# Hybrid attention and Mamba-2 block: state products in three fp32r passes, with smaller rotation tables and a split decay product

## The chip, the cores and the metric

One core of a Trainium2 chip runs the whole program. The metric is the device time of one execution in microseconds. Five engines matter: PE (TensorE, matrix products), DVE (VectorE), ACT (ScalarE), POOL (GpSimd) and SP, whose queue issues the transfers. They run side by side and wait for each other on counters (semaphores), each working through its own instructions in order.

## What is computed

One residual block on 512 tokens of width 1024, all in fp32. A combined input projection gives q, k, v, a gate z, the inputs xBC of a state-space branch, its step sizes dt and two merge gates. Branch A is windowed attention, branch B a chunked state-space scan; both are projected, gated, merged and projected again, and a feed-forward part follows. The change touches branch B:

```python
xdt = x * dt[..., None]
y_diag = jnp.einsum('bgjcls,bcsgjp->bclgjp', cb[:, :, None] * lmat, xdt)
decay_states = jnp.transpose(jnp.exp(a_cs[..., -1:] - a_cs), (0, 3, 4, 1, 2))
states = jnp.einsum('bcsgn,bcsgjp->bcgjpn', bm, xdt * decay_states[..., None])
...
y_off = jnp.einsum('bclgn,cbgjpn->bclgjp', cm, prev)
y_off = y_off * jnp.transpose(jnp.exp(a_cs), (0, 3, 4, 1, 2))[..., None]
```

There are 4 groups of 8 heads of width 64, with a state of 128. The kernel works in chunks of 128 tokens.

## The kernel before

The dense projections are computed in three passes. ACT rounds a weight block to fp32r (`hi`, L535), DVE makes the rest (`lo`, L974), and PE adds rounded x rounded, rounded x rest of the activations, rest x rounded (`features`, L1476 to L1478; `half_features`, L1675 to L1677). Two block buffers take turns, counted by `hi_done`, `lo_done` and `blk_done`.

The attention and state-space work of a group (G = 0 to 3) lies between its projections, in a loop over four token tiles t. For each tile PE runs, in order: the scores (L1800), for t < 3 the 24 matmuls of the next z block (`z_tile`), the state product (L1811, one fp32 product of 512 columns, into bank 7), the turned probabilities (`turn_p`, L1621), for t > 0 the product with the carried state (`from_state`, L1604), the diagonal product (`diagonal`, L1604) and the weighted values (L1640). In the fourth tile the z block and the state product are absent, and parts of the next group's first projection stand between these pieces.

The helpers run in written order too. For a tile:

- ACT: exponentials of the softmax (L759, L761), for t = 0 `tanh_gate(0)` (L772), the rounding of the next weight block (L535) and `skip_x(3)` (L650), then `tanh_gate(t + 1)` (L772), the copy of the turned probabilities to SBUF (L789, on which L1640 waits), the decay factors (`gains`, L638, in two halves around the copy L793 of the attention output), and their exponentials (L644).
- DVE: the maxima of the scores (`maximum`, L1223 to L1227), the masked factors (`masked_gains`, L1215, twice), xdt (`times_dt`, L1240; for t = 0 behind the maxima, for t = 1 behind `masked_gains`, for t = 2 and 3 at the end of the tile before), the division (`divide`, L1231 to L1233, on which `turn_p` waits), the gates (L1208), the rest of the weight block (L974), the scaling and adding of the state (L1261, L1266, L1273) and the sum of y (L1269).
- POOL: xdtd = xdt x decay (L485, on which the state product waits), then `c_dec` for the next tile (L497, one instruction of 128 x 1024, on which `from_state` waits through `grown`).
- SP: the transfers of weights, and the rows that `sums_bc` and `grow_bc` are spread from.

Ahead of the loop in each group ACT copies the turned B to `b_tok` (L619), and DVE masks C x B (L1197). In group 0 alone, the cosine and sine tables are repeated to 128 rows by DVE (L1038, L1040), turned by 8 transposes (L1685), copied by ACT and sent to DRAM in one transfer (L335), from which groups 1 to 3 load them.

## Time and profile before

| | |
|---|---|
| median of 3 runs | 1017.61 us (1017.61 to 1017.72) |
| the profiled execution | 1017.64 us, span 1015.9 us |
| PE busy | 1007.2 us, 99% |
| DVE, ACT, POOL busy | 638.2 us, 481.0 us, 115.9 us |

Matmul records overlap: each is pipelined with the next, so what a matmul costs is read from one start to the next, not from its length. An fp32 matmul shows as two records. A timeline row gives the start, the length, the engine, the line and the tensors, and in brackets the idle time of the engine before it. Rows that follow each other closely from one line are merged, with their number behind the x.

### The profile page before, as it was taken

How to read it: one execution, taken by the hardware profiler on the slowest of the kernel's cores; microseconds unless marked ns; L12 is line 12 of the kernel's file. 1: busy time of each engine (PE TensorE's matmuls, PEld its weight loads, DVE VectorE, ACT ScalarE, POOL GpSimd, SP SyncE). 2: the span in 40 equal slices, each digit the busy share in tenths (PEclk: the TensorE clock that was granted, in tenths of full speed). 3: DMA queues.
4: the chain of work that ended last, by engine and by line, in shares of the span. 5: the costliest groups of instructions: out<-in, count | busy, mean ns of one | idle time of the engine just before them, and what ended most of it. 6: DMA issues, size and time to landing. Idle time of an engine off the chain costs nothing.

```text
span 1015.9 us, 13424 instructions
## 1 busy us (share of the span) xinstructions
PE 1007.2 (99%) x5127; PEld 835.9 (82%) x5127; DVE 638.2 (63%) x853; ACT 481.0 (47%) x825; POOL 115.9 (11%) x172
## 2 busy tenths in 40 slices
PE   9999999999999999999999999999999999999997
PEld 8888788878878887888888888998888888888886
DVE  6798898889879888542322333776666666632114
ACT  6668757755865778232211232644344344331121
POOL 6023003300410320000000030200000000000001
PEclk9999999999999999999999999999999999999999
DMA  6433541435344232423233426233243343232312
GB/s 205 142 119 131 167 118 54 155 125 145 95 166 125 94 130 79 135 83 124 83 110 97 165 83 190 60 84 83 83 121 85 83 122 84 83 125 85 123 42 83
DMA packets 119226, 113.36 MB, mean 112 GB/s; under 512 B 13999, under 2 KB 108811, under 8 KB 119179
## 3 DMA queue, kind: packets, MB, share of 16 engines
q1 hardware_dynamic: 119179, 112.72, 35.5%
q8 instruction: 30, 0.49, 0.2%
q14 instruction: 17, 0.14, 0.0%
HBM read 109.94 MB, written 2.77 MB: 111 GB/s over the span
## 4 chain that ended last, share of the span: by engine, by line
PE 89%; DVE 4%; ACT 3%; POOL 1%; DMA 1%; issue 1%; SPq 1%; DVEq 0%; POOLq 0%; ACTq 0%
PE ps L1476 21%; PE ps L1478 20%; PE ps L1477 20%; PE ps L1485 5%; PE ps L1483 5%; PE ps L1484 5%; PE ps L1604 3%; PE ps L1675 2%; PE ps L1676 2%; PE ps L1677 2%; PE ps L1800 2%; DVE conv L1105 1%; PE ps L1811 1%; DVE wlo L974 1%; PE ps L1640 1%
## 5 line engine op out<-in xcount | busy, mean ns | idle before, releaser
L974 DVE TENSOR_TENSOR wlo<-raw,whi 128x2048 fp32r<-128x2048 f32 (+2 forms) x82 | 184.0, 2245 | 200.4 <-ACT whi L535 200.0
L1476 PE MATMUL ps<-uhi,whi 128*128 128x512 f32 x768 | 301.3, 392 | 0.0
L1478 PE MATMUL ps<-uhi,wlo 128*128 128x512 f32 x768 | 299.0, 389 | 0.0
L1477 PE MATMUL ps<-ulo,whi 128*128 128x512 f32 x768 | 298.9, 389 | 0.0
L535 ACT ACTIVATE whi<-raw 128x2048 fp32r<-128x2048 f32 (+2 forms) x82 | 153.8, 1877 | 167.1 <-PE ps L1485 93.0
L1478 PEld LDWEIGHTS ps<-uhi,wlo 128*128 128x128 f32 x768 | 144.2, 188 | 30.3
L1476 PEld LDWEIGHTS ps<-uhi,whi 128*128 128x128 f32 x768 | 144.2, 188 | 30.1 <-issue 0.8
L1477 PEld LDWEIGHTS ps<-ulo,whi 128*128 128x128 f32 x768 | 144.3, 188 | 29.1
L1405 DVE SCALAR_TENSOR_TENSOR yT<-ps,fpar,yT 128x511 f32<-128x511 f32 x88 | 65.7, 749 | 36.6 <-ACT yT L931 35.0
L931 ACT ACTIVATE yT<-ps,fpar 128x512 f32<-128x512 f32 x44 | 34.1, 780 | 97.8 <-DVE fpar L1400 68.0
L1476 PE MATMUL ps<-rhi,whi 128*128 128x512 f32 x192 | 74.8, 390 | 0.0
L1477 PE MATMUL ps<-rlo,whi 128*128 128x512 f32 x192 | 74.7, 389 | 0.0
L1478 PE MATMUL ps<-rhi,wlo 128*128 128x512 f32 x192 | 74.7, 389 | 0.0
L1483 PE MATMUL ps<-whi,rhi 128*128 128x512 f32 x176 | 68.5, 389 | 0.0
L1484 PE MATMUL ps<-whi,rlo 128*128 128x512 f32 x176 | 68.5, 389 | 0.0
L1485 PE MATMUL ps<-wlo,rhi 128*128 128x512 f32 x176 | 68.5, 389 | 0.0
L1105 DVE SCALAR_TENSOR_TENSOR conv<-ps,par,conv 128x511 f32<-128x511 f32 (+2 forms) x72 | 53.5, 744 | 6.7 <-ACT conv L610 4.9
L425 POOL TENSOR_SCALAR small<-small 128x1 f32<-128x1 f32 x15 | 3.2, 212 | 397.6 <-ACT oT L949 349.2
L638 ACT ACTIVATE decay_m<-sums_bc,sum_s 128x128 f32<-128x128 f32 x128 | 40.4, 390 | 12.1 <-PE ps L1604 12.0
L610 ACT ACTIVATE conv<-ps,par 128x512 f32<-128x512 f32 x24 | 18.7, 781 | 55.8 <-PE ps L1478 55.8
L1476 PEld LDWEIGHTS ps<-rhi,whi 128*128 128x128 f32 x192 | 36.0, 188 | 7.6 <-issue 0.2
L1478 PEld LDWEIGHTS ps<-rhi,wlo 128*128 128x128 f32 x192 | 36.0, 188 | 7.5
(270 smaller groups left out, 1432.5 us busy)
## 6 DMA issues: line engine op xcount, KB each, us to landing
raw<-in_w_in_dram SPq DMA_DIRECT2D x24, 1024.0 KB
raw<-in_w_up_dram SPq DMA_DIRECT2D x44, 512.0 KB
raw<-in_w_down_dram SPq DMA_DIRECT2D x11, 1024.0 KB
sums_bc<-sum_rows_scratch SPq DMA_DIRECT2D x16, 512.0 KB, 3.9
raw<-in_w_ssd_out_dram SPq DMA_DIRECT2D x8, 1024.0 KB
raw<-in_w_in_dram SPq DMA_DIRECT2D x15, 512.0 KB
grow_bc<-sum_rows_scratch SPq DMA_DIRECT2D x12, 512.0 KB, 5.8
raw<-in_w_attn_out_dram SPq DMA_DIRECT2D x4, 1024.0 KB
```

Source lines behind the costliest of these rows:

```text
L535: act.activation(whi[sl][:, 0:width] if into is None else into, raw[sl][:, 0:width], ACT.Copy).then_inc(s["hi_done"], 1)
L638: ins = act.activation(decay_m[:, h, :], sums_bc[:, h, :], ACT.Relu, scale=-1.0, bias=sum_s[:, t, at:at + 1])
L931: act.activation(work[:, v, :], bank(2 * q + v), ACT.Identity, scale=fpar[:, q, FTAPS - 1, v:v + 1], bias=fpar[:, q, FTAPS, v:v + 1]).then ...
L974: dve.tensor_tensor(wlo[sl][:, 0:width] if into is None else into, raw[sl][:, 0:width], h.bitcast(F32), ALU.subtract).then_inc(s["lo_done" ...
L1105: ins = dve.scalar_tensor_tensor(out=conv[:, f, sh:], in0=ps[:, 4 + f % 4, 0:S - sh], scalar=cw[:, k, at:at + 1], in1=conv[:, f, sh:], op0 ...
L1405: ins = dve.scalar_tensor_tensor(out=work[:, v, sh:], in0=ps[:, 2 * q + v, 0:S - sh], scalar=fpar[:, q, k, v:v + 1], in1=work[:, v, sh:], ...
L1476: pe.matmul(bank(b)[:, span], hi_[:, k, c], ah[:, span], start=first and k == ks[0], stop=False)
L1477: pe.matmul(bank(b)[:, span], hi_[:, k, c], al[:, span], start=False, stop=False)
L1478: ins = pe.matmul(bank(b)[:, span], lo_[:, k, c], ah[:, span], start=False, stop=last and k == ks[-1])
L1483: pe.matmul(o, ah, wh, start=first, stop=False)
L1484: pe.matmul(o, al, wh, start=False, stop=False)
L1485: return pe.matmul(o, ah, wl, start=False, stop=last)
```

## The change

The state product of a tile (t < 3) becomes three fp32r passes over `b_round`, `b_rest`, `xdtd_round` and `xdtd_rest`. ACT's copy of B writes `b_round` instead of `b_tok`. DVE makes `b_rest` once a group, between the last `silu` and the mask of C x B. ACT rounds xdtd once a tile, behind the exponentials for t = 0 and 1 and ahead of them for t = 2. POOL makes `xdtd_rest` behind that. The two rest buffers and the rounded one of xdtd share the memory of `qk_rot`.

Three more edits come with it. `c_dec` is computed in four instructions of a quarter each. The xdt of the second tile is made ahead of its maxima. The rotation tables are turned once (4 transposes into 96 rows) and repeated by six transfers to DRAM.

```diff
--- before.py
+++ after.py
@@ -100,12 +100,16 @@
         tri = sb("tri", [P, P], where=gctx)
         above_f = sb("above_f", [P, P], where=gctx)
         qkv_sb = sb("qkv_sb", [P, NT, QKV0], where=gctx)
+        with ExitStack() as tctx:
+            b_rest = sb("b_rest", [P, S], F32R, where=tctx)
+            xdtd_round = sb("xdtd_round", [P, XW], F32R, where=tctx)
+            xdtd_rest = sb("xdtd_rest", [P, XW], F32R, where=tctx)
         qk_rot = sb("qk_rot", [P, NT, QW + 2 * KW], where=gctx)
         rtmp = sb("rtmp", [P, QW + KW], where=gctx)
         va = sb("va", [P, NT + 1, HD], where=gctx)
         qB = sb("qB", [P, QH, S], where=gctx)
         kB = sb("kB", [P, S], where=gctx)
-        b_tok = sb("b_tok", [P, S], where=gctx)
+        b_round = sb("b_round", [P, S], F32R, where=gctx)
         xdt = sb("xdt", [P, XW], where=gctx)
 
         conv = sb("conv", [P, 6, S], where=gctx)
@@ -171,7 +175,7 @@
             "tab_rep", "tab_mm", "tab_sb", "tab_out", "tab_in", "swap_ok", "cos_ok", "v_raw", "vT_mm", "v_ok",
             "qkT_mm", "qkT_sb", "conv_mm", "tapped", "conv_ok", "tanhed", "silu_ok", "tok_mm", "tok_sb", "blocks_ok", "moved_act", "moved_pool",
             "rows_ok", "rows_out", "sums_in", "grow_in", "fell", "lexp", "grown", "skip_ok", "cb_mm", "cbm_ok", "s_mm", "smx", "sexp", "p_ok", "z_mm", "ztanh", "zg_ok",
-            "m_ok", "pT_mm", "pT_sb", "off_mm", "scaled", "y_mm", "y_done", "xdt_ok", "xdtd_ok", "st_mm", "st_ok", "gated", "squared", "sq_ok",
+            "m_ok", "pT_mm", "pT_sb", "off_mm", "scaled", "y_mm", "y_done", "xdt_ok", "xdtd_ok", "xdtd_hi", "xdtd_lo", "b_lo", "st_mm", "st_ok", "gated", "squared", "sq_ok",
             "norm_mm", "mean_ok", "means_out", "means_in", "root_ok", "roots_out", "roots_in", "yn_ok", "o_mm", "o_sb",
             "split_hi", "split_lo", "ga_mm", "ga_tanh", "at_mm", "at_ok", "gb_mm", "gb_tanh", "so_mm", "so_ok",
             "mg_hi", "mg_lo", "mg_lo2", "res_in", "out_mm", "d_sq", "d_rstd", "d_h", "h_sq", "h_rstd", "hn_ok", "hT_mm", "h_plain", "h_hi", "h_ok",
@@ -292,7 +296,7 @@
                 sp.dma_start(sums_bc[:, :, :].rearrange("p h l -> p (h l)"), sums_of(g, t)[0].partition_broadcast(P)).then_inc(s["sums_in"], 16)
 
             def spread_growth(g, t):
-                sp.wait_ge(s["grown"], g * (NT - 1) + t - 1)
+                sp.wait_ge(s["grown"], 4 * (g * (NT - 1) + t - 1))
                 sp.dma_start(grow_bc[:, :, :].rearrange("p h l -> p (h l)"), sums_of(g, t)[1].partition_broadcast(P)).then_inc(s["grow_in"], 16)
 
             def spread_roots(g):
@@ -331,9 +335,12 @@
                 put(n + 4, [(v[:, :, 0:P], rows_of(w_in, 0, KD, C_B + g * P, P)),
                             (v[:, :, P:2 * P], rows_of(w_in, 0, KD, C_C + g * P, P))])
                 if g == 0:
-                    sp.wait_ge(s["tab_sb"], 2)
-                    sp.dma_start(tab_scr, x_tok[:, 0:2, :]).then_inc(s["tab_out"], 16)
-                    sp.wait_ge(s["tab_out"], 16)
+                    sp.wait_ge(s["tab_sb"], 1)
+                    for b in range(4):
+                        sp.dma_start(tab_scr[HALF * b:HALF * (b + 1), 0, :], x_tok[0:HALF, 0, :]).then_inc(s["tab_out"], 16)
+                    for b in range(2):
+                        sp.dma_start(tab_scr[HD * b:HD * (b + 1), 1, :], x_tok[HALF:HALF + HD, 0, :]).then_inc(s["tab_out"], 16)
+                    sp.wait_ge(s["tab_out"], 16 * 6)
                 if g:
                     spread_roots(g - 1)
                 for r in range(2):
@@ -471,7 +478,7 @@
                 if G:
                     root_y(G - 1)
                 pool.wait_ge(s["blocks_ok"], 4 * (G + 1))
-                pool.wait_ge(s["tab_out"], 16)
+                pool.wait_ge(s["tab_out"], 16 * 6)
                 for i, j in POOL_MOVES:
                     to, of = block_move(i, j)
                     pool.tensor_copy(to, of).then_inc(s["moved_pool"], 1)
@@ -484,6 +491,8 @@
                     pool.wait_ge(s["xdt_ok"], T + 1)
                     pool.tensor_tensor(view(xdtd), view(xdt), dec[:, 0, t, group_heads(G)].unsqueeze(2).to_broadcast([P, SH, HD]),
                                        ALU.mult).then_inc(s["xdtd_ok"], 1)
+                    pool.wait_ge(s["xdtd_hi"], G * (NT - 1) + t + 1)
+                    pool.tensor_tensor(xdtd_rest[:, :], xdtd[:, :], xdtd_round[:, :].bitcast(F32), ALU.subtract).then_inc(s["xdtd_lo"], 1)
                     pool.wait_ge(s["grow_in"], 16 * (G * (NT - 1) + t + 1))
                     pool.wait_ge(s["silu_ok"], G * 6 + 6)
                     if t:
@@ -491,12 +500,13 @@
                         pool.wait_ge(s["xdt_ok"], T + 2)
                     else:
                         pool.wait_ge(s["y_mm"], T)
-                        pool.wait_ge(s["tab_mm"], 2)
+                        pool.wait_ge(s["tab_mm"], 1)
                         pool.wait_ge(s["roped"], roped_by(G))
                         pool.wait_ge(s["lo_done"], G * PER_G + 7)
-                    pool.tensor_tensor(c_dec[:, :, :], grow_bc[:, :, :],
-                                       conv[:, 5, (t + 1) * P:(t + 2) * P].unsqueeze(1).to_broadcast([P, SH, P]),
-                                       ALU.mult).then_inc(s["grown"], 1)
+                    for q in range(4):
+                        pool.tensor_tensor(c_dec[:, 2 * q:2 * q + 2, :], grow_bc[:, 2 * q:2 * q + 2, :],
+                                           conv[:, 5, (t + 1) * P:(t + 2) * P].unsqueeze(1).to_broadcast([P, 2, P]),
+                                           ALU.mult).then_inc(s["grown"], 1)
 
             for G in range(NG):
                 group(G)
@@ -616,11 +626,11 @@
 
                 def turned_b():
                     act.wait_ge(s["tok_mm"], G + 1)
-                    act.activation(b_tok[:, :], bank(2), ACT.Copy).then_inc(s["tok_sb"], 1)
+                    act.activation(b_round[:, :], bank(2), ACT.Copy).then_inc(s["tok_sb"], 1)
 
                 def move_x(i, j):
                     act.wait_ge(s["blocks_ok"], 4 * (G + 1))
-                    act.wait_ge(s["tab_out"], 16)
+                    act.wait_ge(s["tab_out"], 16 * 6)
                     to, of = block_move(i, j)
                     ins = act.activation(to, of, ACT.Copy)
                     if (i, j) == ACT_MOVES[-1]:
@@ -666,9 +676,8 @@
                         act.activation(va[0:64, t, :], ps[0:64, t, vc], ACT.Copy).then_inc(s["va_ok"], 1)
                         act.activation(va[64:128, t + 1, :], ps[64:128, t, vc], ACT.Copy).then_inc(s["va_ok"], 1)
                         act.activation(qkv_sb[:, t, 0:QKV0], bank(t, QKV0), ACT.Copy).then_inc(s["qkv_sb"], 1)
-                    for w in range(2):
-                        act.wait_ge(s["tab_mm"], w + 1)
-                        act.activation(x_tok[:, w, :], bank(6 + w), ACT.Copy).then_inc(s["tab_sb"], 1)
+                    act.wait_ge(s["tab_mm"], 1)
+                    act.activation(x_tok[0:HALF + HD, 0, :], ps[0:HALF + HD, 6, :], ACT.Copy).then_inc(s["tab_sb"], 1)
                 else:
                     act.wait_ge(s["o_mm"], G * NT)
                     for f in range(3):
@@ -737,7 +746,7 @@
                 tanh(3)
                 for f in range(3):
                     skip_x(f)
-                act.wait_ge(s["grown"], G * (NT - 1))
+                act.wait_ge(s["grown"], 4 * G * (NT - 1))
                 tap(5)
                 tanh(4)
                 for i, j in ACT_MOVES[0:3]:
@@ -771,7 +780,16 @@
                             act.wait_ge(s["zg_ok"], G * 4 + f - 1)
                         act.activation(tanh_c[:, f % 2, :], bank(f % 2), ACT.Tanh, scale=0.5).then_inc(s["ztanh"], 1)
 
+                    def round_xdtd():
+                        act.wait_ge(s["xdtd_ok"], G * (NT - 1) + t + 1)
+                        act.wait_ge(s["st_mm"], G * (NT - 1) + t)
+                        act.activation(xdtd_round[:, :], xdtd[:, :], ACT.Copy).then_inc(s["xdtd_hi"], 1)
+
+                    if t == 2:
+                        round_xdtd()
                     softmax_exp()
+                    if t < 2:
+                        round_xdtd()
                     if t == 0:
                         tanh_gate(0)
                         hi_next(5)
@@ -1035,10 +1053,8 @@
             link(dve.tensor_scalar(fcw[:, :, 0:KF], fcw[:, :, 0:KF], 0.5, None, ALU.mult))
             dve.wait_ge(s["rope_tab"], 2)
             link(dve.tensor_scalar(sinT[:, :, 0, :], sinT[:, :, 1, :], -1.0, None, ALU.mult))
-            dve.tensor_copy(c_dec[:, 0:4, :].rearrange("p t (b k) -> p t b k", b=4),
-                            cosT[:, :, :].unsqueeze(2).to_broadcast([P, NT, 4, HALF])).then_inc(s["tab_rep"], 1)
-            dve.tensor_copy(c_dec[:, 4:8, :].rearrange("p t (b k) -> p t b k", b=2),
-                            sinT[:, :, :, :].rearrange("p t r k -> p t (r k)").unsqueeze(2).to_broadcast([P, NT, 2, HD])).then_inc(s["tab_rep"], 1)
+            dve.tensor_copy(c_dec[:, 0:4, 0:HALF], cosT[:, :, :]).then_inc(s["tab_rep"], 1)
+            dve.tensor_copy(c_dec[:, 0:4, HALF:HALF + HD], sinT[:, :, :, :].rearrange("p t r k -> p t (r k)")).then_inc(s["tab_rep"], 1)
             b3 = lambda a: a.rearrange("p (t h) -> p t h", t=NT)
 
             def start_dt():
@@ -1193,6 +1209,8 @@
                 taps(5)
                 silu(4)
                 silu(5)
+                dve.wait_ge(s["tok_sb"], G + 1)
+                dve.tensor_tensor(b_rest[:, :], bank(2), b_round[:, :].bitcast(F32), ALU.subtract).then_inc(s["b_lo"], 1)
                 dve.wait_ge(s["cb_mm"], G + 1)
                 dve.tensor_tensor(cb_m, bank(6).rearrange("p (t l) -> p t l", t=NT), tri[:, :].unsqueeze(1).to_broadcast([P, NT, P]),
                                   ALU.mult).then_inc(s["cbm_ok"], 1)
@@ -1239,13 +1257,13 @@
                             dve.wait_ge(s["moved_pool"], len(POOL_MOVES) * (G + 1))
                         dve.tensor_tensor(h8(xdt[:, :]), h8(x_tok[:, t, :]), heads(dt_s[:, t, group_heads(G)], SH, HD), ALU.mult).then_inc(s["xdt_ok"], 1)
 
+                    if t == 1:
+                        times_dt(t)
                     maximum()
                     if t == 0:
                         times_dt(t)
                         dve.wait_ge(s["cbm_ok"], G + 1)
                     masked_gains()
-                    if t == 1:
-                        times_dt(t)
                     divide()
                     if t == 0:
                         gate(0)
@@ -1611,7 +1629,7 @@
                 pe.wait_ge(s["xdt_ok"], T + 1)
                 if t == 0:
                     pe.wait_ge(s["y_done"], max(T - 1, 0))
-                    pe.wait_ge(s["tok_sb"], G + 1)
+                    pe.wait_ge(s["b_lo"], G + 1)
                 products(G, t, xdt, decay_m, t == 0, True).then_inc(s["y_mm"], 1)
 
             def turn_p(G, t):
@@ -1643,7 +1661,7 @@
             def from_state(G, t):
                 T = G * NT + t
                 pe.wait_ge(s["st_ok"], G * (NT - 1) + t)
-                pe.wait_ge(s["grown"], G * (NT - 1) + t)
+                pe.wait_ge(s["grown"], 4 * (G * (NT - 1) + t))
                 if T > 1:
                     pe.wait_ge(s["y_done"], T - 1)
                 if t == 1:
@@ -1680,10 +1698,9 @@
                 if G == 0:
                     first_blocks()
                     pe.wait_ge(s["tab_rep"], 2)
-                    for w in range(2):
-                        for t in range(NT):
-                            ins = pe.transpose(ps[:, 6 + w, t * P:(t + 1) * P], c_dec[:, 4 * w + t, :], ident[:, :])
-                        ins.then_inc(s["tab_mm"], 1)
+                    for t in range(NT):
+                        ins = pe.transpose(ps[0:HALF + HD, 6, t * P:(t + 1) * P], c_dec[:, t, 0:HALF + HD], ident[:, :])
+                    ins.then_inc(s["tab_mm"], 1)
                 else:
                     block_ready(0)
                     pe.wait_ge(s["zg_ok"], G * 4 - 1)
@@ -1715,7 +1732,6 @@
                             pe.wait_ge(s["tab_sb"], 1)
                         elif f == 3:
                             pe.wait_ge(s["mean_ok"], G)
-                            pe.wait_ge(s["tab_sb"], 2)
                         else:
                             pe.wait_ge(s["conv_ok"], G * 6 + (f - 3))
                         features(4 + f % 4, sl, m, u).then_inc(s["conv_mm"] if m == 0 else s["blk_done"], 1)
@@ -1802,13 +1818,16 @@
 
                     if t < NT - 1:
                         z_tile(t + 1)
-                        pe.wait_ge(s["xdtd_ok"], G * (NT - 1) + t + 1)
+                        pe.wait_ge(s["xdtd_hi"], G * (NT - 1) + t + 1)
                         if t:
                             pe.wait_ge(s["st_ok"], G * (NT - 1) + t)
                         else:
-                            pe.wait_ge(s["tok_sb"], G + 1)
+                            pe.wait_ge(s["b_lo"], G + 1)
                             pe.wait_ge(s["conv_ok"], G * 6 + 4)
-                        pe.matmul(bank(7), b_tok[:, c], xdtd[:, :], start=True, stop=True).then_inc(s["st_mm"], 1)
+                        pe.matmul(bank(7), b_round[:, c], xdtd_round[:, :], start=True, stop=False)
+                        pe.matmul(bank(7), b_rest[:, c], xdtd_round[:, :], start=False, stop=False)
+                        pe.wait_ge(s["xdtd_lo"], G * (NT - 1) + t + 1)
+                        pe.matmul(bank(7), b_round[:, c], xdtd_rest[:, :], start=False, stop=True).then_inc(s["st_mm"], 1)
                         turn_p(G, t)
                         if t:
                             from_state(G, t)
```

## Rows read from the trace of the kernel before

**Rows 1.** The page, its first part: busy us, share of the span, instructions.

```profile
PE 1007.2 (99%) x5127; PEld 835.9 (82%) x5127; DVE 638.2 (63%) x853; ACT 481.0 (47%) x825; POOL 115.9 (11%) x172
```

**Rows 2.** The list of waits, PE: line, releaser, us in total, times, longest.

```profile
PE ps L1640 <- ACT pT L789: 0.2, 1, 0.2
```

**Rows 3.** Timeline of PE, group 1, first tile, and below the second tile's diagonal.

```profile
173.02 0.39 PE L1478 MATMUL ps<-uhi,wlo 128*128 128x512 f32 x1
173.25 1.02 PE L1811 MATMUL ps<-xdtd,b_tok 128*128 128x512 f32 x2
174.11 0.60 PE L1621 MATMUL ps<-ident,probs 128*128 128x128 f32 x4
174.64 1.09 PE L1604 MATMUL ps<-decay_m,xdt 128*64 128x128 f32 x16
175.70 0.44 PE L1640 MATMUL ps<-pT,rtmp 128*64 128x128 f32 x4
...
185.07 1.04 PE L1604 MATMUL ps<-decay_m,xdt 128*64 128x128 f32 x16
185.94 0.39 PE L1640 MATMUL ps<-pT,rtmp 128*64 128x128 f32 x4
```

**Rows 4.** Timeline of ACT, group 1, around the first tile.

```profile
166.19 0.60 ACT L619 ACTIVATE b_tok<-ps 128x512 f32<-128x512 f32 x1
...
171.68 0.59 ACT L772 ACTIVATE tanh_c<-ps 128x512 f32<-128x512 f32 x1
172.16 1.92 ACT L535 ACTIVATE whi<-raw 128x2048 fp32r<-128x2048 f32 x1
...
175.05 0.59 ACT L789 ACTIVATE pT<-ps 128x512 f32<-128x512 f32 x1
```

**Rows 5.** Timelines of DVE and then POOL, group 1, first tile.

```profile
167.09 0.69 DVE L1197 TENSOR_TENSOR qkv_sb<-ps,tri 128x512 f32<-128x512 f32 x1 [1.97 <-PE ps L1782]
...
170.22 2.13 DVE L1215 TENSOR_TENSOR decay_m<-decay_m,qkv_sb 128x512 f32<-128x512 f32 x2
...
174.11 2.29 DVE L974 TENSOR_TENSOR wlo<-raw,whi 128x2048 fp32r<-128x2048 f32 x1
...
170.47 1.34 POOL L485 TENSOR_TENSOR xdtd<-xdt,dec 128x512 f32<-128x512 f32 x1 [2.87 <-DVE xdt L1240]
```

**Rows 6.** Timelines of DVE, ACT and PE, group 1, second tile.

```profile
178.11 0.68 DVE L1224 TENSOR_REDUCE sm<-ps 128x4 f32<-128x512 f32 x1
...
179.23 0.16 DVE L1227 TENSOR_TENSOR sm<-sinks,sm 128x4 f32<-128x4 f32 x1
...
181.55 1.41 DVE L1233 TENSOR_TENSOR probs<-probs,sm 128x512 f32<-128x512 f32 x1
...
180.90 0.20 ACT L761 ACTIVATE sm<-sm 128x4 f32<-128x4 f32 x1
...
183.61 0.60 PE L1621 MATMUL ps<-ident,probs 128*128 128x128 f32 x4
```

**Rows 7.** Timelines of POOL, DVE and PE, group 1, third tile.

```profile
187.02 2.40 POOL L497 TENSOR_TENSOR c_dec<-grow_bc,conv 128x1024 f32<-128x1024 f32 x1 [4.61 <-DVE xdt L1240]
189.38 1.05 POOL L485 TENSOR_TENSOR xdtd<-xdt,dec 128x512 f32<-128x512 f32 x1
...
189.48 0.98 DVE L1226 TENSOR_SCALAR sm<-sm 128x4 f32<-128x4 f32 x1
...
192.73 0.69 DVE L1233 TENSOR_TENSOR probs<-probs,sm 128x512 f32<-128x512 f32 x1
...
193.79 0.60 PE L1621 MATMUL ps<-ident,probs 128*128 128x128 f32 x4
```

**Rows 8.** By line: count, busy us, mean ns; L507: ns min/median/max.

```profile
L598 ACT ACTIVATE rhi<-oT 128x512 fp32r<-128x512 f32 x8 | 4.4, 631 | 0.0
...
L507 POOL TENSOR_TENSOR ulo<-oT,uhi x6: 1278/1296/2886, 593.8 to 602.0; 128x512 fp32r<-128x512 f32 x6
...
L1685 PE MATMUL ps<-ident,c_dec 128*128 128x128 f32 x8 | 1.0, 272 | 0.0
```

## The prediction

> **What bounds the kernel now.** I read the page first. PE is busy for 99% of the span [rows 1]. Busy time of PE overlaps itself, though: a record of a 512-column fp32r matmul is 0.39 us long, while the next one starts 0.227 us behind it. So the second view is the list of waits, of PE alone. It names four, and of those in the part that the change touches only one: L1640 waited once for ACT's copy of the turned probabilities (L789), for 0.2 us [rows 2]. Because idle time below about 0.16 us hides inside overlapping records, the third view is the timeline, read by starts. In group 1 the first tile's diagonal products (L1604) take 1.06 us to the start of L1640, the second tile's the same number take 0.87 us [rows 3]. The difference, 0.19 us, is a wait: L789 ends at 175.64 and L1640 starts at 175.70 [rows 3, 4]. The reader is to see that this is no slack at all. PE leads the kernel, but at this place in each group ACT has only just kept up. Groups 2 and 3 repeat the pattern, and group 0 shows it as the wait of 0.2 us.
>
> So the question for each edit is not how much PE work goes, but which of the helpers' queues have room for what is added. PE between a tile's scores and its turned probabilities has one cover only, the 24 matmuls of the next z block.
>
> **State product on PE.** The fp32 product takes 0.86 us, from 173.25 to 174.11 [rows 3]. Three fp32r passes at the 0.227 us of the block before it (173.02 to 173.25) take 0.68 us. So 0.18 us is saved in each of 12 tiles, 2.1 us in all, if no pass waits; the bounds are 0 and this, as the step back to fp32 may take some of it.
>
> The Trainium skill (FP8 and Floating Point Precision, TensorE Precision Notes) says that a true fp32 product is four passes through the array. The trace agrees, as 0.86 us is close to four times 0.213. By the rule alone three passes would save a quarter, 0.21 us a tile or 2.6 us.
>
> **The rotation table.** Eight transposes become four. Together they are busy 1.0 us and their starts span 0.8 us, so the saving lies between 0 and 0.5 us, and I take 0.4 us, half of the starts [rows 8]. The two tables leave in six DMAs instead of one on SP's queue. Behind them on SP stand the z blocks of group 0, and on POOL the moves of x; both are wanted only when all of x, B and C of group 0 has been projected, some 30 us later, so I cost this at nothing. Uncovered it would be a few tenths of a microsecond for each extra issue. One ACT copy and half of the DVE copies go as well, ahead of covered work: nothing.
>
> **The rest of B (DVE, once a group).** It reads PSUM, so I price it as L1197, 0.69 us with the next starting 0.61 us later. It must wait for ACT's copy, which ends at 166.79 [rows 4]. L1197 then starts at about 167.45 in place of 167.09 [rows 5]. The small memset behind it waits for the scores anyway, so of the 0.36 us I let 0.1 come through to xdt and to POOL's xdtd, with bounds 0 and 0.36 us. Who waits: PE's first state product, much later. Nothing more.
>
> **The rounding on ACT (12 times).** Nearest row: the rounding copy L598 of the same shape, 0.63 us [rows 8]. On this queue the next instruction starts about 0.1 us before the last ends (L772 at 171.68, L535 at 172.16 [rows 4]), so one costs the queue 0.52 us. In the first tile it stands between the exponentials and L772, and waits for xdtd, which ends at 171.81 [rows 5], with the 0.1 us above at 171.92. So L772 starts at 171.97 + 0.52 = 172.49 instead of 171.68: +0.81 us. Queued behind it, without a gap, are L772, the weight rounding L535, L650, L772 and L789 [rows 4]. L789 is late by the same 0.81 us, and PE starts L1640 at 176.51 in place of 175.70. This swallows the saving of that tile. Bounds: 0.6 (xdtd ready in time) and 1.1 us.
>
> **The second tile.** DVE's rest of the weights (L974 at 174.11, right behind L535) is late by 0.81 us, and from it to the maxima (L1224 at 178.11) DVE's queue is full [rows 5, 6]. Now xdt is moved ahead of the maxima: +0.61 us (0.69 as L1233 of the same shape alone [rows 7], less 0.08 of overlap on this queue). Today the exponentials start as soon as the maxima (179.39) and ACT's own queue let them, both at nearly the same time, and end at 181.10 [rows 6]. So they end at 182.4 or later (181.10 + 0.81 + 0.61, less 0.1 for what the two differ). To this come POOL's operations. When both engines work on SBUF one of them stands still: L1215's pair took 2.13 us beside xdtd, more than two of L1233's 0.69 us by 0.75, and L1233 itself took 1.41 us in the second tile instead of 0.69 [rows 5 to 7]. In the third tile the scalar-sized L1226 took 0.98 us until xdtd ended [rows 7]. The four quarters of c_dec now start about 0.8 us later, so they and xdtd meet xdt and the maxima. That adds between 0 and 1.5 us. I take 0.7, between the ends, for an end of the exponentials at 183.1.
>
> Then ACT rounds (to +0.62 us), DVE divides (two small ones and L1233, +1.1 us), and POOL makes the rest of xdtd. Its nearest row is L507, the same subtraction into fp32r, with a median of 1.3 us [rows 8]; the other end is xdtd's own 1.05 us [rows 7]. Behind the division it ends at +2.4 us, ahead of it at +1.95 us with the division then late to +2.5 us. Either way PE turns the probabilities (L1621), which waits behind the last pass, at +2.3 to +2.8 us. I take +2.6 us: 183.1 + 2.6 = 185.7, against 183.61 today [rows 6]. The first two tiles together thus cost 2.1 us a group (the 0.81 us is inside it). Bounds: 182.4 + 2.3, that is 1.1 us, and 183.9 + 2.8, that is 3.1 us.
>
> The Trainium skill (SBUF — State Buffer, Who interferes with whom) says that a DVE instruction with two SBUF inputs and a GpSimd one that reads SBUF exclude each other for a whole instruction. The trace agrees: L1233's 1.41 us. Without it the sum of these two tiles would be 1.1 us.
>
> **The third tile.** c_dec and xdtd follow PE's own products here, so what came before drops out. Four quarters are priced as one whole, 2.40 us [rows 7]; a small fixed part each could add 0.4 us. xdtd ends at 190.43 [rows 7]. The rounding now stands before the exponentials and keeps ACT until about 191.0. Today they follow L1227, which follows L1226 (done at 190.46 [rows 7]) and so start at about 190.7. The rest of xdtd runs while DVE multiplies the mask (L1215) and holds it up by about 0.3 us more. Division ends at about 194.1 in place of 193.42, and L1621 starts at 194.15, against 193.79 [rows 7]: 0.4 us, bounds 0 and 0.9 us.
>
> **The fourth tile** has no state product and 12 more matmuls as cover. c_dec's quarters end about as late as PE is: 0, at most 0.3 us.
>
> **The sum.** (2.1 + 0.4) x 4 groups = 10.0 us, less 0.4 for the table: +9.6 us. The profiled execution took 1017.64 us (span 1015.9), and the median of the runs is 1017.61, so 1027.2 us. The low end is (1.1 + 0) x 4 - 0.5 = +3.9, so 1021.5; the high end (3.1 + 0.9 + 0.3) x 4 = +17.2, so 1034.8.
>
> **Rivals.** First, faster or equal: PE is the only bound, and all additions hide in the idle time of ACT (53% of the span) and DVE (37%) [rows 1]. Its place is L789 in each first tile: it decides if L789 can come 0.8 us later without L1640 noticing. Then 2.1 + 0.4 = 2.5 us go, 1015.1 us. For it speaks the 99% of PE. Against it, the 1.06 us beside 0.87 us. Chance 0.07. (By the four-pass rule above 3.0 us would go, 1014.6 us.)
>
> Second: only the ACT queue of the first tile counts, while the earlier xdt and the finer quarters keep everything else covered. Each quarter gives DVE a gap to slip in, where today it waits for 2.40 us. Then 0.81 x 4 - 0.18 x 8 - 0.4 = +1.4 us, 1019.0 us. Against it, DVE's full queue from L974 to L1224. Chance 0.10.
>
> Third: the lock between POOL and DVE falls badly in each tile, quarters cost 0.6 us or more each, and the rest of xdtd always comes after the division: the high end, about 1034 us. Chance 0.10. My forecast has 0.73.
>
> **Chances.** A measurement of this kernel can tell about 0.2%, 2.0 us, from no change. The first rival is faster by more than that in most of its cases (0.05), the rest of it and most of the second (0.08) are the same. So faster 0.05, same 0.10, slower 0.85. The range of 8 in 10 is 1021 to 1033 us; it leaves out the first two rivals and a part of the third.
>
> **What would show it.** L1604 to L1640 in each first tile should grow from 1.06 to about 1.5 to 1.9 us, the wait list of PE should name L789, the exponentials' successor (ACT or POOL) ahead of the last pass, and the division ahead of L1621. If the first tile shows the gap and the second doesn't, the second rival holds. The three passes should start 0.227 us apart where they don't wait. I am wrong if ACT's L772 in the first tile starts at its old distance, or if POOL's rest of xdtd is done before PE ends the z block in the second tile.

## The result and the profile after

The changed kernel takes 1033.64 us (median of 5 runs, 1032.19 to 1034.88) against 1017.72 for the kernel before in the same comparison: 1.0155 times as long, 95% interval 1.0144 to 1.0166. I had forecast 1027.2 us, with a range of 1021 to 1033. The direction was right, the size was too small by 6.4 us, and the time lies just outside the range. The profiled execution took 1033.46 us, its span 1031.7 us, 15.8 us more than before.

The first part of the page of the changed kernel, which answers to [rows 1]:

```profile
PE 1011.7 (98%) x5135; PEld 837.8 (81%) x5135; DVE 648.2 (63%) x857; ACT 486.7 (47%) x836; POOL 141.0 (14%) x220
```

PE still reads 98%. The share says little: one per cent of the span is 10 us, and because a matmul record is longer than the distance to the next one, the idle time that the page shows for PE grows by only 11.3 us (from 8.7 to 20.0) where the span grows by 15.8. DVE, ACT and POOL have 10, 6 and 25 us more to do. The list of waits of PE in the changed kernel answers to [rows 2], which held one wait of 0.2 us:

```profile
PE ps L1830 <- POOL xdtd_rest L495: 4.4, 5, 1.0
PE ps L1827 <- ACT xdtd_round L786: 2.5, 4, 0.6
...
PE ps L1639 <- DVE probs L1251: 1.7, 4, 0.4
PE ps L1658 <- ACT pT L807: 1.1, 4, 0.3
PE ps L1622 <- DVE decay_m L1233: 0.9, 3, 0.3
```

Every helper that the change gave work to is on it. The view that shows sizes is the distance between the scores of one tile and the next on PE, from start to start. The last column but one runs from the fourth tile's scores to the products of the norm sums. The values are of group 1; groups 0 and 2 agree within 0.3 us unless the text says otherwise. In group 3 the last stretch has more cover (26.24 us in both kernels). In e10 the columns hold other work: the second tile has no state product, and the third tile's product lies in the last column.

| kernel | tile 1 | tile 2 | tile 3 | tile 4 and on | time, us |
|---|---|---|---|---|---|
| before | 9.40 | 10.19 | 10.17 | 21.06 | 1017.7 |
| after | 10.18 | 12.23 | 10.68 | 21.48 | 1033.64 |
| e1, fp32 state product | 9.40 | 10.72 | 10.18 | 21.48 | 1020.67 |
| e12, quarters and table alone | 9.40 | 10.44 | 10.20 | 21.46 | 1019.87 |
| e3, xdt late | 10.19 | 11.95 | 10.68 | 21.48 | 1030.66 |
| e4, no rest of xdtd | 10.18 | 10.73 | 10.64 | 21.53 | 1026.21 |
| e7, rest on DVE | 10.18 | 11.61 | 10.63 | 21.55 | 1029.40 |
| e6, unused rounding | 10.09 | 10.19 | 10.17 | 21.05 | 1019.96 |
| e8, skip_x later | 9.21 | 10.19 | 10.20 | 21.02 | 1016.66 |
| e9, e6 and e8 | 9.48 | 10.61 | 10.20 | 21.00 | 1019.01 |
| e10, product one tile later | 9.70 | 10.24 | 10.01 | 21.86 | 1021.40 |

The worst place is the second tile. Its product in the kernel before (timeline of PE, group 1; what follows it is in [rows 6]), then the passes and the turned probabilities behind them in the changed kernel (timeline of PE, group 1):

```profile
182.76 1.02 PE L1811 MATMUL ps<-xdtd,b_tok 128*128 128x512 f32 x2
...
187.84 0.50 PE L1827 MATMUL ps<-xdtd_round,b_round 128*128 128x512 f32 x1 [0.65 <-ACT xdtd_round L786]
188.18 0.40 PE L1828 MATMUL ps<-xdtd_round,b_rest 128*128 128x512 f32 x1
189.59 0.50 PE L1830 MATMUL ps<-xdtd_rest,b_round 128*128 128x512 f32 x1 [1.01 <-POOL xdtd_rest L495]
189.93 0.60 PE L1639 MATMUL ps<-ident,probs 128*128 128x128 f32 x4
```

Two waits stand in front of passes that should have been the saving. From the first pass to L1639 it takes 2.09 us, where the fp32 product took 0.85. The helpers at that place, as the timelines of DVE, then ACT, then POOL show them (the last row is the third of the four quarters by itself):

```profile
182.50 1.13 DVE L1258 TENSOR_TENSOR xdt<-x_tok,dt_s 128x512 f32<-128x512 f32 x1
...
184.26 0.98 DVE L1243 TENSOR_TENSOR sm<-sm,sinks 128x4 f32<-128x4 f32 x1
...
187.72 0.69 DVE L1251 TENSOR_TENSOR probs<-probs,sm 128x512 f32<-128x512 f32 x1
...
187.06 0.21 ACT L770 ACTIVATE sm<-sm 128x4 f32<-128x4 f32 x1
187.16 0.63 ACT L786 ACTIVATE xdtd_round<-xdtd 128x512 fp32r<-128x512 f32 x1
...
180.95 3.27 POOL L507 TENSOR_TENSOR c_dec<-grow_bc,conv 128x256 f32<-128x256 f32 x4 [3.52 <-DVE wlo L992]
184.18 1.04 POOL L492 TENSOR_TENSOR xdtd<-xdt,dec 128x512 f32<-128x512 f32 x1
187.87 1.67 POOL L495 TENSOR_TENSOR xdtd_rest<-xdtd,xdtd_round 128x512 fp32r<-128x512 f32 x1 [2.65 <-ACT xdtd_round L786]
...
182.33 0.75 POOL L507 TENSOR_TENSOR c_dec<-grow_bc,conv 128x256 f32<-128x256 f32 x1
```

xdt takes 1.13 us against 0.68 where it is alone: it starts at 182.50 and gets on only when the third quarter ends at 183.08. The four-element L1243 takes 0.98 us in place of 0.16 and ends as xdtd does, at 185.22. Together POOL's instructions hold DVE up by 0.45 + 0.82 = 1.27 us here. Later POOL stands still instead: the rest of xdtd takes 1.67 us, since DVE's division (187.72 to 188.41) was first. xdtd was ready at 185.22, but ACT reached its rounding only behind the exponentials.

The first tile, in the timelines of PE and then DVE (changed kernel, group 1):

```profile
178.62 1.09 PE L1622 MATMUL ps<-decay_m,xdt 128*64 128x128 f32 x16
...
179.98 0.44 PE L1658 MATMUL ps<-pT,rtmp 128*64 128x128 f32 x4 [0.26 <-ACT pT L807]
...
176.26 1.72 DVE L1251 TENSOR_TENSOR probs<-probs,sm 128x512 f32<-128x512 f32 x1
```

The distance between the two PE rows is 1.36 us, against 1.06 [rows 3]. The diagonal products themselves start 0.49 us later than before, counted from the tile's scores (8.24 against 7.75 us), because the rest of xdtd and the division, which takes 1.72 us beside it, hold PE ahead of them.

### The profile page after: what moved, and what is told of

It reads as the page before. It is cut to its first block, busy times and chain, and to the rows that moved or that the text cites. A ratio compares the mean times of both kernels' runs of the same rounds, so it can differ in the third digit from the quotient of the medians.

```text
span 1031.7 us, 13516 instructions
## 1 busy us (share of the span) xinstructions
PE 1011.7 (98%) x5135; PEld 837.8 (81%) x5135; DVE 648.2 (63%) x857; ACT 486.7 (47%) x836; POOL 141.0 (14%) x220
## 4 chain that ended last, share of the span: by engine, by line
PE 79%; DVE 10%; ACT 4%; issue 2%; POOL 2%; SPq 2%; DMA 1%; POOLq 0%; DVEq 0%; ACTq 0%
PE ps L1494 18%; PE ps L1495 18%; PE ps L1496 18%; PE ps L1503 5%; PE ps L1501 5%; PE ps L1502 5%; PE ps L1622 2%; DVE wlo L992 2%; PE ps L1693 1%; PE ps L1694 1%; PE ps L1695 1%; DVE conv L1121 1%; DVE decay_m L1233 1%; ACT probs L768 1%; ACT decay_m L648 1%
## 5 line engine op out<-in xcount | busy, mean ns | idle before, releaser
L648 ACT ACTIVATE decay_m<-sums_bc,sum_s 128x128 f32<-128x128 f32 x128 | 40.4, 390 | 12.3 <-PE ps L1622 12.2
L484 POOL COPY x_tok<-zg 32x512 f32<-32x512 f32 x40 | 27.5, 686 | 122.8 <-DVE zg L1136 120.7
L507 POOL TENSOR_TENSOR c_dec<-grow_bc,conv 128x256 f32<-128x256 f32 x48 | 35.7, 777 | 51.5 <-DVE xdt L1258 37.5
```

Source lines behind the costliest of these rows:

```text
L507: pool.tensor_tensor(c_dec[:, 2 * q:2 * q + 2, :], grow_bc[:, 2 * q:2 * q + 2, :], conv[:, 5, (t + 1) * P:(t + 2) * P].unsqueeze(1).to_bro ...
L648: ins = act.activation(decay_m[:, h, :], sums_bc[:, h, :], ACT.Relu, scale=-1.0, bias=sum_s[:, t, at:at + 1])
```

## The experiments

**Undoing the passes.**

```diff
-    pe.matmul(bank(7), b_round[:, c], xdtd_round[:, :], start=True, stop=False)
-    pe.matmul(bank(7), b_rest[:, c], xdtd_round[:, :], start=False, stop=False)
-    pe.wait_ge(s["xdtd_lo"], G * (NT - 1) + t + 1)
-    pe.matmul(bank(7), b_round[:, c], xdtd_rest[:, :], start=False, stop=True).then_inc(s["st_mm"], 1)
+    pe.matmul(bank(7), b_round[:, c], xdtd[:, :], start=True, stop=True).then_inc(s["st_mm"], 1)
```

> The changed kernel with the state product back in one fp32 pass from b_round and xdtd (plain fp32 buffers); no rounding on ACT, no rests on POOL and DVE. The smaller table, the quarters of c_dec and the earlier xdt stay. Theory (the helpers' queues, above all the rounding and the rest of xdtd, take the time): about 1019 us, 1018 to 1021; what is left is 0.4 us a group ahead of the fourth tile's from_state and some tenths in the second tile. Rival (the two reordering edits, quarters and earlier xdt, carry most of the loss): 1027 us or more.

1020.67 us (1.0027 of before, 1.0017 to 1.0037). The run also leaves out the roundings and both rests, which the lines above don't show. All this together costs 13.0 us, which includes falls of the clock at 1.6 us each (below). The other edits together cost about 3 us net, although they add nothing to PE. The rival falls.

**One edit at a time.** c_dec in one instruction:

```diff
-    for q in range(4):
-        pool.tensor_tensor(c_dec[:, 2 * q:2 * q + 2, :], ...).then_inc(s["grown"], 1)
+    pool.tensor_tensor(c_dec[:, :, :], ...).then_inc(s["grown"], 4)
```

> The changed kernel with c_dec in one instruction again. Four quarters took 2.8 us in the trace of after, the whole 2.4. Theory: the fourth tile's from_state waits 0.4 us less in each group, while xdt in the second tile must wait for the end of the whole instruction, 0.4 us later: 1031 to 1034 us, no clear change. Rival (quarters are the loss): under 1028 us.

1031.57 us (1.0129, 1.0112 to 1.0146): as expected, small. The stretch from the fourth tile's scores falls back to 21.02 us. The second tile takes 12.42 us in group 3, 0.2 more than after, and 13.7 to 13.8 us in groups 0 to 2, because the clock falls there (below). Counted from the first tile's scores in group 1, xdt ends 0.25 us later than after (13.50 against 13.25 us), but L1242, which is L1243 in after, is held up less (0.60 against 0.98 us), and the last pass starts 0.12 us earlier (19.09 against 19.21 us).

The third tile falls from 10.68 to 10.47 us, which I had not expected. The changed kernel has this chain in its third tile (timelines of POOL, then ACT, group 1):

```profile
196.13 1.03 POOL L492 TENSOR_TENSOR xdtd<-xdt,dec 128x512 f32<-128x512 f32 x1
...
197.19 0.63 ACT L786 ACTIVATE xdtd_round<-xdtd 128x512 fp32r<-128x512 f32 x1 [0.88 <-POOL xdtd L492]
```

The quarters stand ahead of xdtd on POOL, and ACT's rounding waits for it ahead of the exponentials. The rounding starts 4.40 us behind the tile's scores here and 3.98 us in e2. So 0.21 of the third tile's 0.51 us are the quarters.

The second tile's xdt back behind the masked factors:

```diff
-    if t == 1:
-        times_dt(t)
     maximum()
...
     masked_gains()
+    if t == 1:
+        times_dt(t)
     divide()
```

> The changed kernel with the second tile's xdt back behind the masked factors. Theory: the exponentials of the second tile end 0.7 to 1 us earlier, but xdtd, its rounding and its rest come later; PE turns the probabilities some 0.5 to 0.8 us earlier: 1030 to 1032 us. Rival (the earlier xdt was needed and covers the rounding): 1034 us or more.

1030.66 us (1.0128, 1.0111 to 1.0145), in the expected place, but partly by luck. The second tile is only 0.3 us shorter in each group where 0.5 to 0.8 was expected; much of the other half of the 3.0 us can be the clock, which does not fall in this profile. The earlier xdt did not pay even with the rounding to serve.

The quarters and the table without anything else:

> The kernel before with the smaller table and the quarters of c_dec; the xdt of the second tile in its old place, the product in fp32. It divides what e1 showed: the second tile 0.53 us longer, the stretch from the fourth tile's scores 0.42 us longer. Theory: the quarters (2.8 instead of 2.4 us) are the 0.42 us in groups 0 to 2, the second tile stays at 10.2 us, so the earlier xdt is the 0.53 us; about 1018.6 us. Rival (the quarters cost the second tile as well): the second tile at 10.7 us, about 1020.6 us.

1019.87 us (1.0019, 1.0010 to 1.0028). Neither expectation held, it lies between the two: the second tile takes 10.44 us, so of the 0.53 us in e1 the quarters make 0.25 and the earlier xdt 0.28. The quarters alone cost at two places. The fourth tile's c_dec in the changed kernel is the reason for the 0.42 us there, in the timeline of POOL and then PE:

```profile
204.45 2.85 POOL L507 TENSOR_TENSOR c_dec<-grow_bc,conv 128x256 f32<-128x256 f32 x4 [4.91 <-DVE xdt L1258]
...
207.40 1.09 PE L1622 MATMUL ps<-c_dec,state 128*64 128x128 f32 x16
208.78 1.09 PE L1622 MATMUL ps<-decay_m,xdt 128*64 128x128 f32 x16 [0.29 <-DVE decay_m L1233]
```

Four quarters take 2.85 us against 2.40 us for the whole [rows 7], and the products start 1.38 us apart (1.03 before), because DVE's masked factors, held up behind c_dec, come later too.

**Where the passes cost.** Without the rest of xdtd and its pass:

```diff
-    pool.tensor_tensor(xdtd_rest[:, :], xdtd[:, :], xdtd_round[:, :].bitcast(F32), ALU.subtract)...
...
-    pe.wait_ge(s["xdtd_lo"], G * (NT - 1) + t + 1)
-    pe.matmul(bank(7), b_round[:, c], xdtd_rest[:, :], start=False, stop=True)...
```

> The changed kernel without POOL's rest of xdtd and without the third pass that reads it, so the states lack that term. Theory: in the second tile the wait ahead of the third pass (1.2 us) goes, in the third tile the lock of POOL against DVE goes (0.4 us), in the first nothing, as ACT's queue ends last there: about 7 us less than after, 1026 to 1028 us. Rival (ACT's roundings are the whole loss, the rest is hidden): 1031 us or more.

1026.21 us (1.0085, 1.0068 to 1.0102); the states lack the term of the third pass. The second tile falls from 12.23 to 10.73 us, which is e1's 10.72: all that the passes cost there hangs on the rest of xdtd and the pass that reads it. The first tile stays at 10.18. The third falls only by 0.04 us, where I had expected 0.4: there 0.21 us are the quarters (e2), and what is left, about 0.3 us, fits the rounding ahead of the exponentials; no run took that rounding away by itself. The list of waits of PE in this kernel names what remains: ACT's copy in the first tile, the division in the third, the rounding in the second:

```profile
PE ps L1656 <- ACT pT L805: 4.7, 4, 1.3
PE ps L1637 <- DVE probs L1249: 2.6, 4, 0.7
PE ps L1825 <- ACT xdtd_round L784: 2.2, 4, 0.6
```

The rest of xdtd made by DVE instead:

```diff
+    if t == 2:
+        dve.tensor_tensor(xdtd_rest[:, :], xdtd[:, :], xdtd_round[:, :].bitcast(F32), ALU.subtract)...
     divide()
+    if t < 2:
+        dve.tensor_tensor(xdtd_rest[:, :], ...)
```

> The changed kernel with the rest of xdtd made by DVE (behind the division for the first and second tile, ahead of it for the third) instead of POOL. Theory (POOL's rest is slow, 1.3 us, and shuts DVE's two-input instructions out): the second tile's last pass starts 0.4 us earlier, the third tile takes 0.1 to 0.3 us less, the first stays, as ACT ends last there: 1.5 to 3 us less than after. Rival (what counts is that the rest follows the rounding at all, whoever makes it): within 1 us of after.

1029.40 us (1.0115, 1.0098 to 1.0132): 4.2 us less than after, more than the 1.5 to 3 expected. The second tile falls by 0.62 us, 2.5 us in four groups, the third only by 0.05. Most of the rest of the difference can be the half-clock stretch that this profile lacks (below). Making the rest on POOL explains 0.6 of the 1.5 us that the rest of xdtd costs in the second tile. For the remaining 0.9 us the trace shows the order on DVE: the division ends at 187.97, the rest, made behind it, at 188.57, and the last pass starts at 188.63 (group 1). No run made the rest ahead of the division in this tile.

**The first tile: is ACT's queue full?** First the table alone, as the base:

> The kernel before with the smaller rotation table alone (4 transposes, 6 transfers). Theory: 0.35 to 0.45 us less on PE ahead of the first projection blocks, nothing else: the tiles stay at 9.40, 10.19, 10.17 us; about 0.4 us under before. Rival (the six transfers delay a later block): at or above before.

1017.43 us (0.9996, 0.9987 to 1.0006), 0.4 us under before as expected, though the interval doesn't tell it from nothing. Then with ACT's rounding in each first tile, which nobody reads:

```diff
     softmax_exp()
+    if t == 0:
+        round_xdtd()
```

> As e5, and ACT rounds xdtd in the first tile of each group at the place of the change, with nobody reading the result; the product stays fp32. Theory (ACT's queue from the exponentials to the copy of the turned probabilities is full): the first tile goes from 9.40 to about 10.1 us in each group, 2.8 us over e5 in all. Rival (the queue has room, and the first tile's loss comes from the passes and their waits): the tile stays at 9.4 and the time at that of e5.

1019.96 us (1.0023, 1.0013 to 1.0032), 2.5 us over e5. One unused instruction of 0.63 us makes PE wait, as the timelines of ACT and PE in this kernel show (group 1):

```profile
172.14 0.63 ACT L783 ACTIVATE xdtd_round<-xdtd 128x512 fp32r<-128x512 f32 x1
...
176.05 0.59 ACT L802 ACTIVATE pT<-ps 128x512 f32<-128x512 f32 x1
...
174.94 1.09 PE L1615 MATMUL ps<-decay_m,xdt 128*64 128x128 f32 x16
176.69 0.44 PE L1651 MATMUL ps<-pT,rtmp 128*64 128x128 f32 x4 [0.66 <-ACT pT L802]
```

The distance is now 1.75 us, against 1.06 [rows 3]. The passes are not needed for the first tile's loss. The counterpart is to take something out of this queue:

```diff
     hi_next(5)
-    skip_x(3)
...
     act.activation(pT[:, :, :]...)
+    if t == 0:
+        skip_x(3)
```

> As e5, with skip_x(3) on ACT moved behind the copy of the turned probabilities in the first tile. Theory: the wait of 0.16 to 0.2 us that the trace of before shows ahead of L1640 goes, the first tile takes about 9.2 us: 0.8 us under e5. Rival (no queue matters, PE alone does): equal to e5.

1016.66 us (0.9990, 0.9980 to 0.9999), 0.8 us under e5 as expected. The distance from L1614 to L1650 falls to 0.93 us, with no wait left. Both together:

> As e6 with skip_x(3) moved as in e8: the same number of ACT instructions, one of them out of the way. Theory: the rounding then costs almost nothing, the first tile takes 9.4 to 9.5 us and the time is within 0.6 us of e5. Rival (the rounding costs by its mere presence, through memory or counters): as e6.

1019.01 us (1.0013, 1.0004 to 1.0023), 1.6 us over e5 and not within 0.6: a miss. The first tile is as forecast (9.48 us), but the second takes 10.61 us. The row of its state product (timeline of PE, this kernel):

```profile
182.99 1.13 PE L1821 MATMUL ps<-xdtd,b_round 128*128 128x512 f32 x2 [0.17 <-POOL xdtd L492]
```

PE waits for xdtd, which waits for xdt on DVE, whose full queue begins with the rest of the weight block, and that follows ACT's rounding of it, still behind the copy of xdtd. skip_x(3) was moved out of the way of the probabilities, but the weight block is as late as in e6, while PE reaches the second tile sooner. An instruction can be moved out of one wait and not be free for that.

**All passes, in another order.** The products of the second and third tile one tile later on PE, with c_dec whole, xdt late and skip_x(3) moved:

```diff
+    if t > 1:
+        state_product(t - 1)
     if t < NT - 1:
         z_tile(t + 1)
+        if t == 0:
+            state_product(0)
         turn_p(G, t)
```

DVE adds the state in the next tile, and ACT rounds the third tile's xdtd behind the copy of the turned probabilities.

> All three passes, with the order changed: the state product of the second and third tile is issued by PE one tile later, behind the next scores, ACT rounds xdtd of the third tile where it has idle time, skip_x(3) stands behind the copy of the turned probabilities, c_dec is whole and the second tile's xdt late, as before the change. Theory (PE's passes are cheaper than the fp32 product and the whole loss is waiting on helpers that could be had elsewhere): the second tile falls from 12.2 to about 10 us and the total comes to 1017 to 1020 us. Rival (the added helper work can't be placed without loss): 1025 us or more.

1021.40 us (1.0034, 1.0022 to 1.0047), 1.4 us above my bounds, but 12.2 us under after, with the same arithmetic. Where the helpers are done in time, the passes are cheaper than the fp32 product (timeline of PE, this kernel):

```profile
188.63 0.47 PE L1835 MATMUL ps<-xdtd_round,b_round 128*128 128x512 f32 x1
188.94 0.39 PE L1836 MATMUL ps<-xdtd_round,b_rest 128*128 128x512 f32 x1
189.17 0.39 PE L1838 MATMUL ps<-xdtd_rest,b_round 128*128 128x512 f32 x1
189.40 0.40 PE L1502 MATMUL ps<-uhi,whi 128*128 128x512 f32 x1
...
184.80 0.66 PE L1647 MATMUL ps<-ident,probs 128*128 128x128 f32 x4 [0.70 <-DVE probs L1251]
```

0.77 us in place of 0.86, where 0.68 was forecast. What is left is in the last row, where the second tile's probabilities lost the cover of its product (the tile takes 10.24 us without a state product, before it took 10.19 us with one), and in the first tile (0.3 us, its product was not moved).

**The version that beats both** is e8. Since its gain is near what can be measured, it ran again in five rounds:

> The same program as e8 (smaller table, skip_x(3) behind the copy of the turned probabilities, nothing else), in more rounds, since its gain is about as large as the measurement can tell. Theory: 1.0 to 1.2 us under before (0.4 from the table, 0.2 us from each first tile), ratio 0.9985 to 0.9995 with an interval below 1. Rival: the first measurement was chance and the interval holds 1.

1016.66 us (1.18 us under before; 0.9986, 0.9977 to 0.9995), as expected. It keeps the fp32 product.

## Why the prediction was wrong

*First tile*: the size was right, +0.78 us measured (9.40 to 10.18) against 0.81, and so was the queue that decides: e6 gets 0.70 us from an unused rounding alone, and e4 keeps the 10.18 us without the rest of xdtd. The sign I gave did not show: L1604 to L1640 was to grow to 1.5 to 1.9 us and reads 1.36. The rest of xdtd and the division had held PE before that place, which I had not put into this tile; it costs nothing more only because ACT's copy still ends last.

*Second tile*: the mechanism held, the terms were too small. The tile itself grew by 2.03 us, where the 2.1 us that I gave to both tiles leave 1.3. I put the end of the exponentials at 183.1; counted from the first tile's scores it is 0.7 us later. The step that failed is the one that gave 0.7 us to POOL's operations in a range of 0 to 1.5: they held DVE for 1.27 us (0.45 in xdt, 0.82 in L1243). The other 0.1 us is the rest of the weights, which starts 0.90 us late (8.12 against 7.22 us behind the first tile's scores) and not 0.81. The step behind it was right: +2.65 us from the end of the exponentials (187.28) to L1639 (189.93), against +2.6. A slip beside it: without POOL's operations my terms give 182.4 + 2.6 - 183.61 = 1.4 us for the two tiles, not the 1.1 us that I wrote, which is the low bound.

*Third tile*: +0.51 us against 0.4, with other parts than mine. e4 shows nearly all of it without the rest of xdtd, so my 0.3 us for POOL holding L1215 was no part of it. e2 shows 0.21 us of it to be the quarters, which I had priced at nothing.

*Fourth tile*: the step "four quarters are priced as one whole", and the 0 us that followed, failed. They took 2.85 us, not 2.40, and it came through as 0.42 us in three groups. I had the extra 0.4 us in the text and left it out of the sum.

*Table*: right. From the first of its transposes to the first scores PE takes 0.37 us less in the profile (42.96 to 42.59), and e5 gives 0.4.

*The clock*: not foreseen. In the changed kernel's profile the second tile of group 2 takes 13.85 us instead of 12.23. The stretches of four microseconds around it:

```profile
280.00:284.00 4.00, 3.04 (x13) 1.87 (x11) 3.40 (x9) 2.60 (x11) 1.35 (x2) 1.00 0.85 254
284.00:288.00 4.00, 3.32 (x25) 2.91 (x27) 0.20 (x2) 0.60 (x1) 0.63 (x1) 0.65 0.02 4
288.00:292.00 4.00, 4.00 (x39) 3.57 (x36) 3.36 (x6) 2.73 (x10) 1.95 (x3) 0.93 0.00 0
```

The columns are the stretch, its length, the busy time of PE, PE's weight loads, DVE, ACT and POOL, the granted clock, and the transfers. Just behind waits of 0.63 and 1.01 us (group 2) the clock falls to 0.65 on the mean of the second stretch, a part of it at 1.2 instead of 2.4 GHz. That costs 1.6 us once.

The sum of the profile: 4 x 0.78 for the first tiles, 4 x 2.03 for the second, 4 x 0.51 for the third, 3 x 0.42 for the fourth, 1.6 for the clock, less 0.4, is 15.7 us, and 15.8 were measured. Of the 6.2 us that my sum of 9.6 lacks, the second tiles make 2.9 (4 x 0.73), the clock 1.6, the fourth tiles 1.3 and the third 0.4. The range failed as well: my own high end was 1034.8 us and would have held the result, and I cut it to 1033. The tiles did not reach that end (2.81 us of at most 3.1 in the first two, 0.51 of 0.9 in the third; only the fourth passed its 0.3 with 0.42). Without the 1.6 us of the clock the result lies inside the range, as the run of 1032.19 us does. What put it outside is a term that stood in no sum of mine, on top of the tiles.

Two places of the Trainium skill were weighed. The exclusion of DVE and GpSimd (SBUF — State Buffer, Who interferes with whom) acted as it says, in both directions: L1258 took 1.13 us, L495 1.67 us. The four passes of true fp32 (FP8 and Floating Point Precision, TensorE Precision Notes) promised a quarter of the product; where nothing waited 0.09 of 0.86 us was saved, as the first pass took 0.31 us behind the fp32 scores of e10, and 0.23 us behind the fp32r matmuls in the first tile of the changed kernel.

## What to carry to other kernels

Three cheap passes in place of a dear one move the work from PE to the engines that make the rounded parts. Count them first, at the narrowest place: here 0.1 us on PE was bought with 0.5 us of ACT and 1.3 us of POOL, in a chain (exponentials, rounding, rest, last pass, probabilities) that could not overlap in this order. And a cost that stands as a possibility in the text belongs in the sum or at least in the range, here the 0.4 us of the quarters.

Read PE's slack from the starts of its instructions, not from its busy share: 99% and 98% stood on both sides of a loss of 16 us, and the idle time behind them grew by 11, while 1.06 beside 0.87 us had told where it would begin. An instruction that seems free because its engine is idle half of the time is free only at the place where it is put.

## What the runs showed of the hardware

Within the tiles the clock fell only behind short idle times of PE, and in these traces only in the second tile. In e2 it fell in three groups. Their stretches, and that of the fourth group, where it didn't:

```profile
94.00:98.00 4.00, 3.30 (x29) 3.06 (x31) 0.55 (x2) 0.60 (x1) 0.64 (x1) 0.70 0.00 0
189.00:193.00 4.00, 2.99 (x17) 2.16 (x19) 1.13 (x2) 1.01 (x2) 1.66 (x1) 0.78 0.10 39
285.00:289.00 4.00, 2.99 (x15) 2.04 (x17) 1.07 (x2) 0.94 (x2) 1.60 (x1) 0.72 0.08 20
381.00:385.00 4.00, 2.83 (x29) 2.16 (x31) 1.38 (x3) 1.19 (x3) 1.67 (x1) 1.00 0.08 33
```

Each fall cost 1.6 us, as in the changed kernel: from the last pass to the next scores it takes 4.81 us in e2's group 1 and 3.20 us in its group 3. The 13.7 us of the tile are only 1.3 above group 3's 12.42, because group 3 lost 0.3 us ahead of the first pass (xdtd starts 13.98 us behind the first tile's scores there, 13.67 in group 1).

The number of falls changes from run to run of the same program. The changed kernel took 1032.19 us at a mean granted clock of 0.999, 1033.46 to 1033.66 at 0.997 and 1034.88 at 0.995; e2 took 1029.91 us at 0.999, 1031.24 and 1031.90 at 0.997 and 1034.82 at 0.994. The profile at 0.997 holds one fall, the one at 0.994 three. So the changed kernel takes about 1032 us without a fall, by my estimate from these times.

The waits alone don't tell where it falls. In e2 PE waited 0.55 and 1.01 us in the three groups where it fell, and 0.86 and 1.01 us in the one that was spared; in the changed kernel all four groups have 0.63 to 0.65 and 1.01 us, and one fell. What decides between them stays open; no run was made for it.

Splitting a POOL instruction has a price: 128 x 1024 took 2.40 us, four of 128 x 256 took 2.82 to 2.85 where DVE did not stand in the way, and 3.27 where it did.
